# A bidirectional RWKV-7 scan whose value vectors are transposed once, ahead of the scan

## The chip, the core and the metric

The kernel runs on one NeuronCore of a Trainium2 chip. The metric is the device time of one execution in microseconds; the median of three runs of the kernel before is 2909.15 us. The engines are TensorE (PE in the profile, with its weight loads as PEld), VectorE (DVE), ScalarE (ACT), GpSimd (POOL) and SyncE (SP). Each has its own instruction stream, and they meet at semaphores only. DMAs are issued by SP, POOL and, in the changed kernel, ACT.

## What is computed

One layer of a hybrid encoder over 1024 + 256 tokens of width 1024. The part that matters here is the RWKV-7 time mixing: eight heads of size 64, scanned once forwards and once backwards, the two results added. For one direction the reference does, for each token t and head:

```python
Sa = jnp.einsum('bhij,bhj->bhi', S, a_t)
S = S * w_t[:, :, None, :] + Sa[..., None] * b_t[:, :, None, :] + v_t[..., None] * k_t[:, :, None, :]
y = jnp.einsum('bhij,bhj->bhi', S, r_t)
```

`r`, `k` and `v` come from a projection and a token shift. `w`, `a`, `b` and the `k` in use depend on the direction `d`; `v` is the same for both. Differential attention, an output projection, a router with sixteen experts and a final norm follow or lie around it.

## The kernel before

The program is a row of blocks, one behind the other, with all engines meeting between them: input projection and token shift, the feature stage, attention, the scan, the output projection with the norm of the scan's output, the router and the experts, the final norm. The change touches four of them.

**Projection.** The shifted projection lies in SBUF as `zt`, features on partitions and tokens along the row: tiles 0 to 3 are r, 4 to 7 k, 8 to 11 v, then two tiles for the small products. POOL stores the twelve tiles of r, k and v to `feat` in DRAM with one DMA (line 212), 7680 KB.

**Feature stage (lines 434 to 555).** 28 items, seven for each of four tiles f, in this order: kk, sig 0, ic 0, bonus, sig 1, ic 1, gate. For each item PE makes three matmuls of 512, 512 and 256 columns into one of two PSUM sets (banks 0 to 2 or 4 to 6), ACT reads them with one instruction of 1280 columns, and the result is stored to `feat`: by SP for sig, ic and gate (line 443), by POOL for kk and bonus (line 451). kk and bonus also need DVE ahead of PE (lines 526 to 530) and behind ACT (lines 540 to 550). ACT and PE take turns through `pre_psum` and `pset_read`: PE may start item n when ACT has read item n - 2. For kk, ACT takes a square root, for which it loads another table (line 492), and goes back to the sigmoid's table at sig 0 (line 502).

**Scan (lines 835 to 1123).** Ten steps of 128 tokens in two chunks of 64; the two directions go side by side, and each head pair is two 64 x 64 products on the two halves of PE's rows. A step has PE products for the pairs (`bt`, `kt` by `ar`), masks on DVE, a turn of `invT`, five levels that build a triangular inverse, and then two chunk parts (c = 0, 1) with the state. In a level PE makes 64 instructions (`ax`), ACT copies them (line 984), PE makes 128 more (`xax`), and DVE adds them in (lines 1076 and 1078); in levels 2 to 4 DVE also does one of the `rates` instructions of the next step (lines 1022 to 1030, the first of them at line 1024 waits for the next step's inputs). Between `ax` and `xax` of levels 2, 3 and 4 PE turns one operand each from feature rows to token rows, `TOKENS`: v, b and k, for both directions, 64 instructions at a time (line 884 through `turned`), and ACT copies each turned bank to SBUF (line 988). The turned v, `tokv`, is first read in the chunk parts, lines 938 to 940.

**What SP loads in the scan (lines 837 to 853).** For each step five inputs `cin` for each direction, as 512-byte pieces on 128 partitions, once `cin_free` says that DVE has used the last ones (line 1045); then v for each direction into `vb`, as 512-byte pieces, once the v of the step before has been turned (`tok_psum`). SP works through these in order, so `cin` of step g + 1 stands behind v of step g.

**Final norm (lines 1833 to 1873).** ACT, DVE and SP hand tiles on through `rmsf` and `yf_ready`.

Of the kernel before, what the change touches and what calls it, by code (L numbers as in the profile page):

```python
# [8 lines left out]
P = 128  # L9
# [44 lines left out]
def build(nc, tokens, gains, sub_g, w_in, lam_qk, par, w2, a2, g2, w_out, w_router,  # L54
# [6 lines left out]
    ds = bass.ds  # L61

    feat = nc.dram_tensor("feat", (N_FEAT, P, NT), F32).ap()
    resid = nc.dram_tensor("resid", (NT, D), F32).ap()
    h2 = nc.dram_tensor("h2", (NT, D), F32).ap()

    with ExitStack() as ctx:
# [99 lines left out]
        with nc.Block() as block:  # L167
# [41 lines left out]
            @block.gpsimd  # L209
            def _(pool):  # L210
                pool.wait_ge(mix_done, 3 * RT + 2)
                pool.dma_start(feat[0:3 * RT].rearrange("t p n -> p t n"), zt[:, 0:3 * RT, :]).then_inc(z_stored, 16)

            @block.scalar
            def _(act):
# [199 lines left out]
        oba_stored = [sem(f"oba_stored{b}") for b in range(2)]  # L415
        obv_stored = [sem(f"obv_stored{b}") for b in range(2)]
        act_small = sem("act_small")
        lam_dot = sem("lam_dot")

        items = []  # L420
# [13 lines left out]
        with nc.Block() as block:  # L434
# [21 lines left out]
            @block.tensor  # L456
            def _(pe):
                pe.wait_ge(tables_in, 5 * 16)
                for n, (what, f, d, _) in enumerate(items):
                    if what in ("kk", "bonus"):  # L460
                        pe.wait_ge(sq_ready, n_sums[n + 1])
                    if n >= 2:
                        pe.wait_ge(pset_read, n - 1)
                    if n == acts[0]:
                        pe.wait_ge(tanh_done, 1)
                        pe.wait_ge(lora_in, 5 * 16)
                    for o, c in CHUNKS:
                        dst = ps[:, (n % 2) * 2048 + o:(n % 2) * 2048 + o + c]
                        if what in ("kk", "bonus"):
                            ins = pe.matmul(dst, onesbd[:, :], sq[:, n_sums[n] % 2, o:o + c], start=True, stop=True)  # L470
                        elif what == "gate":
                            ins = pe.matmul(dst, g2s[:, f * P:(f + 1) * P], zt[0:GATE, Z_GATE, o:o + c],
                                            start=True, stop=True)
                        else:
                            w = (d if what == "sig" else 2 + d) * RW + f * P
                            ins = pe.matmul(dst, loraw[:, w:w + P], zt[:, Z_LORA, o:o + c], start=True, stop=True)
                    ins.then_inc(pre_psum, 1)

            @block.scalar
            def _(act):  # L480
                act.activation(zt[0:64, Z_LORA, :], zt[0:64, Z_LORA, :], ACT.Tanh)
                act.activation(zt[0:GATE, Z_GATE, :], zt[0:GATE, Z_GATE, :], ACT.Sigmoid).then_inc(tanh_done, 1)
                act.wait_ge(lam_dot, 1)
                act.activation(small[:, 18:20], small[:, 16:18], ACT.Exp).then_inc(act_small, 1)
                for n, (what, f, d, _) in enumerate(items):
                    src = ps[:, (n % 2) * 2048:(n % 2) * 2048 + NT]
                    act.wait_ge(pre_psum, n + 1)
                    if what in ("kk", "bonus"):
                        i = n_sums[n]
                        if i >= 2:  # L490
                            act.wait_ge(obv_full, i - 1)
                        act.activation(tmp[:, i % 2], src, ACT.Sqrt if what == "kk" else ACT.Copy)
                        act.drain().then_inc(root_ready, 1)
                    else:
                        a = n - n_sums[n]
                        if a >= 2:
                            act.wait_ge(oba_stored[a % 2], 16 * (a // 2))
                        if what == "gate":
                            act.copy(oba[:, a % 2], src)
                        else:  # L500
                            first = P_W0 if what == "sig" else P_A0
                            act.activation(oba[:, a % 2], src, ACT.Sigmoid,
                                           bias=pars[:, first + RT * d + f:first + RT * d + f + 1])
                        act.drain().then_inc(oba_full, 1)
                    act.drain().then_inc(pset_read, 1)

            @block.vector
            def _(v):
# [240 lines left out]
        o2 += 2 * W  # L749
        kt = [at(o2 + d * W, NI, C) for d in range(2)]  # L750
        o2 += 2 * W
        vb = [at(o2 + d * W, NI, C) for d in range(2)]
        o2 += 2 * W
        bm = [at(o2 + d * 2 * W, NI, 2, C) for d in range(2)]
        o2 += 4 * W
        km = [at(o2 + d * 2 * W, NI, 2, C) for d in range(2)]
# [24 lines left out]

        cin_in = [sem(f"cin_in{d}") for d in range(2)]
        cin_free = [sem(f"cin_free{d}") for d in range(2)]
        vb_in = [sem(f"vb_in{d}") for d in range(2)]
        zeroed = sem("zeroed")
        cum_ready = [sem(f"cum_ready{d}") for d in range(2)]
        exp_ready = [sem(f"exp_ready{d}") for d in range(2)]
# [14 lines left out]
        u_psum = [sem(f"u_psum{d}") for d in range(2)]  # L802
        y_psum = [sem(f"y_psum{d}") for d in range(2)]
        y_read = [sem(f"y_read{d}") for d in range(2)]
        NTOK = 3
        NPR = NL + 4

        TOKENS = {2: ((0, 0), (1, 0)), 3: ((0, 1), (1, 1)), 4: ((0, 2), (1, 2))}
        assert NL == 5

        STEPS = [(0, T0 // (2 * C), n) for n in range(T0 // (2 * C))] + \
# [23 lines left out]
        with nc.Block() as block:  # L835
            @block.sync
            def _(sp):
                for g in range(NG):
                    for d in range(2):
                        first = tokens_of(g, d)  # L840
                        if g:
                            sp.wait_ge(cin_free[d], g)
                        for q, t in ((0, F_R), (1, F_K), (2, F_KK), (3, F_SIG + RT * d), (4, F_IC + RT * d)):
                            sp.dma_start(cin[d][:, q].rearrange("p (a b) -> p a b", b=2 * C),
                                         feat[t:t + RT, :, first:first + 2 * C].rearrange("t p n -> p t n")
                                         ).then_inc(cin_in[d], 16)
                    for d in range(2):
                        first = tokens_of(g, d)
                        if g:
                            sp.wait_ge(tok_psum[d], NTOK * (g - 1) + 1)  # L850
                        sp.dma_start(flat(vb[d]).rearrange("p (a b) -> p a b", b=2 * C),
                                     feat[F_V:F_V + RT, :, first:first + 2 * C].rearrange("t p n -> p t n")
                                     ).then_inc(vb_in[d], 16)

            @block.gpsimd
            def _(pool):
# [13 lines left out]
            def _(pe):  # L870
# [16 lines left out]
                def step(g):  # L887
# [16 lines left out]
                    for l in range(1, NL + 1):  # L904
# [7 lines left out]
                        for dt, q in TOKENS.get(l, ()):  # L912
                            if q == 0:
                                pe.wait_ge(masks_ready[dt], 3 * g + 3)
                                pe.wait_ge(vb_in[dt], 16 * g + 16)
                            else:
                                pe.wait_ge(tok_read[dt], NTOK * g + q)
                            x = (vb, bt, kt)[q][dt]
                            for i in range(NI):
                                ins = turned(at_bank(dt, 3, i), x[:, i])  # L920
                            ins.then_inc(tok_psum[dt], 1)
# [10 lines left out]
                    for c in range(2):  # L932
                        for d in range(2):
                            pe.wait_ge(state_ready[d], 2 * g + c + 1)
                            if c == 0:
                                pe.wait_ge(tok_read[d], NTOK * (g + 1))
                            for f in range(RT):
                                i = 2 * f + place(d, c)
                                heads(at_bank(d, 3, f), ar[d][par][:, i, 0], state[d][:, f], stop=False)
# [25 lines left out]
            def _(act):  # L965
# [11 lines left out]
                def step(g):  # L977
# [3 lines left out]
                    for l in range(1, NL + 1):  # L981
# [3 lines left out]
                                     packed(bank(4 * d, W // 2), l)).then_inc(prod_ready[d], 1)  # L985
                        for dt, q in TOKENS.get(l, ()):
                            act.wait_ge(tok_psum[dt], NTOK * g + q + 1)
                            act.copy(flat((tokv, tokb, tokk)[q][dt]),
                                     bank(4 * dt + 3)).then_inc(tok_read[dt], 1)
                    for c in range(2):  # L990
                        for d in range(2):
# [563 lines left out]
        with nc.Block() as block:  # L1555
# [178 lines left out]
            def _(v):  # L1734
# [101 lines left out]
        xf_in = sem("xf_in")  # L1836
        XF = [(x_in[0], 16 * (NTT // 2)), (x_in[1], 16 * (NTT // 2)), (x6_in[0], 16 * (NTT // 2)),
              (x6_in[1], 16 * (NTT // 2)), (xf_in, 0)]
        rmsf = sem("rmsf")
        yf_ready = sem("yf_ready")  # L1840
        out_stored = sem("out_stored")

        with nc.Block() as block:
            @block.sync
            def _(sp):
# [3 lines left out]
                    if b == 0:  # L1849
                        sp.dma_start(gf, gains[2:3, :].partition_broadcast(P)).then_inc(tables_in, 16)  # L1850
                for t in range(NTT):
                    sp.wait_ge(yf_ready, t + 1)
                    sp.dma_start(out[t * P:(t + 1) * P, :], xf[:, t]).then_inc(out_stored, 16)
                sp.wait_ge(out_stored, 16 * NTT)

# [1 line left out]
            def _(act):  # L1857
                for t in range(NTT):
# [1 line left out]
                    act.activation(jf, xf[:, t], ACT.Square, accum_out=small[:, t:t + 1])  # L1860
                    act.drain()  # L1861
                    act.activation(small[:, 16 + t:17 + t], small[:, t:t + 1], ACT.Sqrt,  # L1862
                                   bias=cst[:, 0:1], scale=1.0 / D).then_inc(rmsf, 1)

            @block.vector
            def _(v):
                v.wait_ge(tables_in, 9 * 16)
                for t in range(NTT):
                    v.wait_ge(rmsf, t + 1)
                    v.reciprocal(small[:, 32 + t:33 + t], small[:, 16 + t:17 + t])  # L1870
                    v.drain()  # L1871
                    v.scalar_tensor_tensor(xf[:, t], xf[:, t], small[:, 32 + t:33 + t], gf,  # L1872
                                           ALU.mult, ALU.mult).then_inc(yf_ready, 1)


def masks():
# [55 lines left out]
```

## Time and profile before

| | us |
|---|---|
| median of three runs | 2909.15 (2907.29, 2909.15, 2909.81) |
| the profiled execution, first to last instruction (its span) | 2908.7 |
| feature stage in it | 395 to 478 |
| scan in it | 691 to 1293, its ten steps from 722 |
| experts and what follows | to the end |

The profile gives no time for the profiled execution other than its span, which lies between the lowest and the highest of the runs. Busy time counts the union of the instructions of an engine. Matmuls are pipelined, so the distance from one start to the next says more than the length of one. In the rows of a timeline the columns are start in us, length in us, engine, line, operation, output and input, count, and in brackets the idle time of the engine ahead of it and what ended it. PEq, DVEq, ACTq and SPq are the engines' sequencers.

### The profile page before, as it was taken

Reading aid. Unit: us, or ns where it says so; the run is one execution under the profiler, and the core shown is the slowest. Engines: PE = TensorE matmul, PEld = TensorE weight load, DVE = VectorE, ACT = ScalarE, POOL = GpSimd, SP = SyncE. Lnnn points to the kernel's source line nnn. Section 1 sums busy time; section 2 is a strip of 40 time slices with the busy share of each in tenths; the row PEclk is TensorE's granted clock in tenths of the full one; section 3 lists DMA queues with packets and bytes.
Section 4 is the critical chain, followed back from the end, with each engine's and each line's share of the span. In section 5 each row is a group of like instructions: output and inputs, shape, how many; then the busy total and the mean of one; then the engine's idle time right before and its main releaser. Section 6 shows DMA issues by size and latency. Waiting matters only on the chain. (4 is left out here: it accounts for less than half of the span.)

```text
span 2908.7 us, 90329 instructions
## 1 busy us (share of the span) xinstructions
PE 2672.2 (92%) x39296; PEld 2128.5 (73%) x39296; DVE 1926.5 (66%) x3170; ACT 1408.9 (48%) x2125; POOL 297.7 (10%) x251
## 2 busy tenths in 40 slices
PE   5999988996999999997946999999999999999994
PEld 3455544665999999984526888888888888888882
DVE  4244147886555555634258888898888888899872
ACT  3211145774222222222224676667667667667753
POOL 0000000002211221113200010000000110000100
PEclk8999998997999999997977999999999999999997
DMA  3113125003212221125317999999999999999974
GB/s 124 40 43 124 55 101 213 1 1 80 55 48 55 76 55 48 47 84 187 117 58 281 328 320 322 330 338 321 323 331 328 320 326 321 324 346 321 318 263 161
DMA packets 283495, 547.81 MB, mean 188 GB/s; under 512 B 13376, under 2 KB 97088, under 8 KB 283168
## 3 DMA queue, kind: packets, MB, share of 16 engines
q1 hardware_dynamic: 274320, 508.63, 50.1%
q0 software_dynamic: 8848, 34.08, 4.5%
q8 instruction: 295, 4.83, 0.7%
q14 instruction: 32, 0.26, 0.0%
HBM read 490.24 MB, written 52.43 MB: 187 GB/s over the span
## 5 line engine op out<-in xcount | busy, mean ns | idle before, releaser
L1738 DVE SCALAR_TENSOR_TENSOR arena<-arena 128x1024 f16<-128x1024 f32 x768 | 898.2, 1219 | 49.6 <-ACT arena L1683 42.2
L1635 PE MATMUL ps<-arena 128*128 128x160 f16 x12288 | 857.4, 233 | 7.3 <-DVE arena L1773 4.2
L1635 PEld LDWEIGHTS ps<-arena 128*128 128x128 f16 x12288 | 853.8, 98 | 11.0 <-DVE arena L1773 4.6
L1683 ACT ACTIVATE arena<-arena 128x1024 f16<-128x1024 f32 x768 | 760.1, 1049 | 90.8 <-PE ps L1663 90.4
L879 PE MATMUL ps<-arena 64*64 64x32 f32 (+2 forms) x14080 | 500.9, 224 | 22.7 <-DVEq L1044 21.4
L879 PEld LDWEIGHTS ps<-arena 64*64 64x64 f32 x14080 | 481.7, 135 | 28.7 <-DVEq L1044 21.6
L1653 PE MATMUL ps<-arena 128*128 128x512 f16 x1536 | 342.6, 379 | 0.0
L387 PE MATMUL ps<-arena 128*128 128x512 f16 (+1 forms) x1584 | 285.7, 344 | 0.7 <-ACT arena L236 0.7
L1653 PEld LDWEIGHTS ps<-arena 128*128 128x128 f16 x1536 | 145.1, 98 | 176.9 <-DVE arena L1738 6.3
L387 PEld LDWEIGHTS ps<-arena 128*128 128x128 f16 x1584 | 154.9, 98 | 131.8 <-ACT arena L236 1.2
L1704 ACT ACTIVATE arena<-ps 128x160 f32<-128x160 f32 x256 | 77.8, 304 | 258.0 <-PE ps L1635 257.8
L865 POOL TENSOR_TENSOR arena<-arena,lvl 128x512 f32<-128x512 f32 x100 | 123.8, 1277 | 429.0 <-DVEq L1054 428.2
L1076 DVE TENSOR_TENSOR arena<-arena,ps 128x256 f32<-128x256 f32 x80 | 33.7, 421 | 183.2 <-PE ps L879 183.2
L1766 DVE SCALAR_TENSOR_TENSOR arena<-ps,arena 128x160 f32<-128x160 f32 x256 | 82.0, 320 | 102.6 <-ACT arena L1704 101.0
L305 DVE SCALAR_TENSOR_TENSOR arena<-arena 128x1024 f16<-128x1024 f32 x22 | 26.9, 1225 | 181.2 <-ACT arena L241 181.2
L984 ACT COPY arena<-ps 128x256 f32<-128x256 f32 x100 | 37.7, 377 | 203.2 <-PE ps L879 203.2
L241 ACT ACTIVATE arena<-arena 128x1024 f16<-128x1024 f32 x22 | 23.1, 1055 | 217.5 <-PE ps L387 217.5
L1385 PE MATMUL ps<-arena 128*128 128x512 f16 x480 | 108.9, 385 | 13.6 <-POOL arena L1375 13.6
L1585 POOL TENSOR_TENSOR carry<-carry 1x1 f32<-1x1 f32 x16 | 2.9, 183 | 1086.3 <-ACT arena L1721 1086.3
L652 ACT ACTIVATE arena<-arena 128x1024 f32<-128x1024 f32 (+1 forms) x80 | 81.6, 1020 | 44.5 <-DVE arena L702 44.4
L602 PE MATMUL ps<-arena 64*128 64x512 f32 (+1 forms) x288 | 89.3, 635 | 13.3 <-PEq L434 8.6
L1385 PEld LDWEIGHTS ps<-arena 128*128 128x128 f16 x480 | 47.5, 100 | 68.4 <-issue 17.3
(227 smaller groups left out, 2770.2 us busy)
## 6 DMA issues: line engine op xcount, KB each, us to landing
arena<-w_gate SPq DMA_DIRECT2D x128, 1024.0 KB, 6.3
arena<-w_up SPq DMA_DIRECT2D x128, 1024.0 KB, 6.4
arena<-w_down SPq DMA_DIRECT2D x128, 1024.0 KB, 6.9
arena<-feat SPq DMA_DIRECT2D x120, 256.0 KB, 4.6
feat<-arena SPq DMA_DIRECT2D x20, 640.0 KB, 3.0
arena<-w_in SPq DMA_DIRECT2D x21, 512.0 KB, 3.9
arena<-tokens SPq DMA_DIRECT2D x20, 512.0 KB, 4.0
feat<-arena POOLq DMA_DIRECT2D x1, 7680.0 KB, 22.8
```

The costliest lines, as they stand in the source:

```text
L387: ins = pe.matmul(ps[:, b * 2048 + o:b * 2048 + o + c], wb2[:, b, w, k * P:(k + 1) * P], hT2[:, x, k, o:o + c], start=(k == 0 and n == 0), ...
L602: ins = pe.matmul(ps[:, m * T0 + o:m * T0 + o + w], qk[rows, h, t0 + i * P:t0 + (i + 1) * P], qk[rows, HEADS_A + h, t0 + o:t0 + o + w], st ...
L652: act.activation(sc[:, u % 2, m, 0:n], sc[:, u % 2, m, 0:n], ACT.Exp, bias=srow[:, u % NR, m:m + 1], accum_out=srow[:, u % NR, 2 + m:3 + m ...
L865: pool.tensor_tensor(alv[d][:, l - 1], bm[d][:, :, 0], lvl[:, d, l:l + 1, :].broadcast_to([P, NI, C]), ALU.mult).then_inc(lvl_masked[d], 1)
L879: ins = pe.matmul(out[h], lhsT[h], rhs[h], start=start, stop=stop)
L1385: ins = pe.matmul(bank(2 * b + half), ot2[:, b, x, k], wo2[:, k, w, half * 512:(half + 1) * 512], start=(k == 0 and n == 0), stop=(k == KD ...
L1635: ins = pe.matmul(ps[:, o:o + SLOTS], part(4 * c + 2 * w + k // 4, pw) [:, k % 4, f * P:(f + 1) * P], xT2[:, px, k], start=(k == 0 and i = ...
L1653: pe.matmul(bank(2 + half), hid2[:, px, n, 0:CAP0], part(k, pw)[:, f, half * 512:(half + 1) * 512], start=first, stop=last)
L1683: act.activation(split[k % SPLIT][:, q * PW:(q + 1) * PW], ring[k % RING][:, q * PW:(q + 1) * PW], ACT.Copy, scale=W_SCALE).then_inc(w_hi, 1)
L1704: act.activation(sil[:, n % 2], ps[:, (n % 2) * 512:(n % 2) * 512 + SLOTS], ACT.Silu, scale=1.0 / W_SCALE).then_inc(silu_ready, 1)
L1738: v.scalar_tensor_tensor(split[k % SPLIT][:, WCH + q * PW:WCH + (q + 1) * PW], ring[k % RING][:, q * PW:(q + 1) * PW], W_SCALE, split[k % ...
L1766: v.scalar_tensor_tensor(h32[:, n % 2], ps[:, (n % 2) * 512 + SLOTS:(n % 2) * 512 + 2 * SLOTS], 1.0 / W_SCALE, sil[:, n % 2], ALU.mult, AL ...
```

## The change

A new DRAM tensor `vtok` holds v with tokens as rows. In the feature stage, after every other item from 3 to 21, PE turns one tile of 128 tokens with four full 128 x 128 transposes into a free bank (3 or 7), ACT copies the bank to SBUF and issues its store to `vtok`. In the scan v isn't turned any more: SP loads `tokv` from `vtok`, four DMAs for each step and direction (chunk by head half, 64 partitions with four pieces of 256 bytes), after the step before has finished with `tokv` (`y_psum`). `TOKENS` keeps b at level 2 and k at level 4. POOL's store leaves v out. The final norm uses two older semaphores in place of two of its own.

```diff
-                pool.dma_start(feat[0:3 * RT].rearrange("t p n -> p t n"), zt[:, 0:3 * RT, :]).then_inc(z_stored, 16)
+                pool.dma_start(feat[0:2 * RT].rearrange("t p n -> p t n"), zt[:, 0:2 * RT, :]).then_inc(z_stored, 16)
...
+        turned_v = at(E_ + 2 * KD * P, 2, RW)
...
+        V_AFTER = {2 * t + 3: t for t in range(NTT)}
...
+                    if n in V_AFTER:
+                        t = V_AFTER[n]
+                        if t >= 2:
+                            pe.wait_ge(vt_read, t - 1)
+                        for vf in range(RT):
+                            ins = pe.transpose(bank(3 + 4 * (t % 2))[:, vf * P:(vf + 1) * P],
+                                               zt[:, 2 * RT + vf, t * P:(t + 1) * P], ident[:, :])
+                        ins.then_inc(vt_psum, 1)
...
                     act.drain().then_inc(pset_read, 1)
+                    if n in V_AFTER:
+                        t = V_AFTER[n]
+                        act.wait_ge(vt_psum, t + 1)
+                        if t >= 2:
+                            act.wait_ge(vt_stored[t % 2], 16 * (t // 2))
+                        act.copy(turned_v[:, t % 2], bank(3 + 4 * (t % 2)))
+                        act.drain().then_inc(vt_read, 1)
+                        act.dma_start(vtok[t * P:(t + 1) * P, :], turned_v[:, t % 2]).then_inc(vt_stored[t % 2], 16)
+                for b in range(2):
+                    act.wait_ge(vt_stored[b], 16 * (NTT // 2))
...
-        NTOK = 3
+        NTOK = 2
...
-        TOKENS = {2: ((0, 0), (1, 0)), 3: ((0, 1), (1, 1)), 4: ((0, 2), (1, 2))}
+        TOKENS = {2: ((0, 0), (1, 0)), 4: ((0, 1), (1, 1))}
...
                         if g:
-                            sp.wait_ge(tok_psum[d], NTOK * (g - 1) + 1)
-                        sp.dma_start(flat(vb[d]).rearrange("p (a b) -> p a b", b=2 * C),
-                                     feat[F_V:F_V + RT, :, first:first + 2 * C].rearrange("t p n -> p t n")
-                                     ).then_inc(vb_in[d], 16)
+                            sp.wait_ge(y_psum[d], 2 * g)
+                        for h in range(2):
+                            for c in range(2):
+                                sp.dma_start(tokv[d][h * C:(h + 1) * C].rearrange("p (f c) k -> p f c k", c=2)[:, :, c],
+                                             vtok[first + c * C:first + (c + 1) * C, :]
+                                             .rearrange("p (f h k) -> p f h k", h=2, k=C)[:, :, h]
+                                             ).then_inc(tokv_in[d], 16)
...
-                                pe.wait_ge(vb_in[dt], 16 * g + 16)
...
-                            x = (vb, bt, kt)[q][dt]
+                            x = (bt, kt)[q][dt]
...
                                 pe.wait_ge(tok_read[d], NTOK * (g + 1))
+                                pe.wait_ge(tokv_in[d], 64 * g + 64)
...
-                            act.copy(flat((tokv, tokb, tokk)[q][dt]),
+                            act.copy(flat((tokb, tokk)[q][dt]),
...
-                    sp.wait_ge(yf_ready, t + 1)
+                    sp.wait_ge(h6_ready, NTT + t + 1)
```

## Rows read from the trace of the kernel before

**Rows 1.** Busy time of each engine in two stretches: feature stage, then scan steps.
```profile
core 0: us, PE busy (x) PEld busy (x) DVE busy (x) ACT busy (x) POOL busy (x), PEclk, DMA share, GB/s
395.00:478.00 83.00, 64.38 (x168) 32.23 (x168) 65.93 (x34) 52.90 (x42) 5.08 (x8) 0.93 0.57 227
722.00:1293.00 571.00, 562.76 (x17765) 555.33 (x17762) 303.93 (x574) 146.40 (x332) 122.53 (x99) 1.00 0.19 50
```
**Rows 2.** Groups of instructions, 700 to 1300: busy us, mean ns, idle before.
```profile
L884 PE MATMUL ps<-ident,arena 64*64 64x64 f32 x2560 | 83.4, 219 | 0.1
L988 ACT COPY arena<-ps 128x512 f32<-128x512 f32 x60 | 35.2, 586 | 28.4 <-PE ps L884 28.4
```
**Rows 3.** Timeline of PE, levels 1 to 5 of one step.
```profile
1012.92 7.75 PE L879 MATMUL ps<-arena 64*64 64x32 f32 x256
1020.50 2.06 PE L884 MATMUL ps<-ident,arena 64*64 64x64 f32 x64
1022.39 5.88 PE L879 MATMUL ps<-arena 64*64 64x32 f32 x192
1028.10 2.06 PE L884 MATMUL ps<-ident,arena 64*64 64x64 f32 x64
1029.99 5.88 PE L879 MATMUL ps<-arena 64*64 64x32 f32 x192
```
**Rows 4.** Timeline of SP in the scan: cin, then v.
```profile
883.08 7.69 SPq L844 DMA_DIRECT2D arena<-feat  x10
904.87 1.29 SPq L851 DMA_DIRECT2D arena<-feat  x2
941.88 8.94 SPq L844 DMA_DIRECT2D arena<-feat  x10
```
**Rows 5.** Timeline of DVE, and PE's first state product, in the same step.
```profile
885.92 0.40 DVE L1092 TENSOR_TENSOR state<-state,ps 128x256 f32<-128x256 f32 x1
887.49 0.40 DVE L1092 TENSOR_TENSOR state<-state,ps 128x256 f32<-128x256 f32 x1
908.52 0.69 DVE L1024 TENSOR_TENSOR arena<-arena 128x512 f32<-128x512 f32 x1
910.84 0.69 DVE L1024 TENSOR_TENSOR arena<-arena 128x512 f32<-128x512 f32 x1
929.48 0.25 PEld L879 LDWEIGHTS ps<-state,arena 64*64 64x64 f32 x4
```
**Rows 6.** DMA issues of the whole execution: count, KB each, median us to landing.
```profile
arena<-feat SPq DMA_DIRECT2D x120, 256.0 KB, 4.6
arena<-w_in SPq DMA_DIRECT2D x21, 512.0 KB, 3.9
arena<-w_in SPq DMA_DIRECT2D x1, 384.0 KB, 3.7
```
**Rows 7.** Line 844: its DMA issues in ns, then their landing.
```profile
L844 SPq DMA_DIRECT2D arena<-feat x100: 359/530/2789, 691.6 to 1180.7; - x100
DMA to landing us min/median/max: 3.0/4.7/6.9
```
**Rows 8.** Timeline of ACT, one round of the feature stage.
```profile
422.33 1.24 ACT L492 ACTIVATE arena<-ps 128x1280 f32<-128x1280 f32 x1 [1.15 <-PE ps L470]
423.78 1.28 ACT L502 ACT_TABLE_LOAD   x1 [0.22 <-issue]
425.08 1.33 ACT L502 ACTIVATE arena<-ps,pars 128x1280 f32<-128x1280 f32 x1
426.64 1.33 ACT L502 ACTIVATE arena<-ps,pars 128x1280 f32<-128x1280 f32 x1 [0.23 <-PE ps L476]
435.59 1.23 ACT L499 COPY arena<-ps 128x1280 f32<-128x1280 f32 x1 [0.89 <-DMA feat<-arena]
439.39 1.24 ACT L492 ACTIVATE arena<-ps 128x1280 f32<-128x1280 f32 x1 [1.08 <-PE ps L470]
```
**Rows 9.** Timeline of PE and DVE in that round.
```profile
426.65 2.39 PE L470 MATMUL ps<-arena,onesbd 128*128 128x512 f32 x6
436.93 2.42 PE L470 MATMUL ps<-arena,onesbd 128*128 128x512 f32 x6 [1.45 <-DVE arena L528]
424.52 8.15 DVE L542 RECIPROCAL arena<-arena 128x1280 f32<-128x1280 f32 x1
```
**Rows 10.** Transposes of 128 x 128 float32 in attention, timeline of PE.
```profile
503.84 1.06 PE L614 MATMUL ps<-ident,arena 128*128 128x128 f32 x8
```
**Rows 11.** DMA issues of the feature stage by SP and POOL, in ns.
```profile
L443 SPq DMA_DIRECT2D feat<-arena x20: 319/320/351, 409.3 to 471.0; - x20
L212 POOL DMA_DIRECT2D feat<-arena x1: 1270/1270/1270, 271.8 to 271.8; - x1
```
**Rows 12.** Waits of SP, 395 to 480: total us, times, longest.
```profile
SPq L445 <- DMA feat<-arena: 5.9, 1, 5.9
```

More of the change, by code:

```diff
@@ L63, in build @@
     feat = nc.dram_tensor("feat", (N_FEAT, P, NT), F32).ap()
+    vtok = nc.dram_tensor("vtok", (NT, RW), F32).ap()
     resid = nc.dram_tensor("resid", (NT, D), F32).ap()
@@ L417, in build @@
         act_small = sem("act_small")
+        turned_v = at(E_ + 2 * KD * P, 2, RW)
+        vt_psum = sem("vt_psum")
+        vt_read = sem("vt_read")
+        vt_stored = [sem(f"vt_stored{b}") for b in range(2)]
+        V_AFTER = {2 * t + 3: t for t in range(NTT)}
         lam_dot = sem("lam_dot")
@@ L751, in build @@
         o2 += 2 * W
-        vb = [at(o2 + d * W, NI, C) for d in range(2)]
-        o2 += 2 * W
         bm = [at(o2 + d * 2 * W, NI, 2, C) for d in range(2)]
@@ L783, in build @@
         cin_free = [sem(f"cin_free{d}") for d in range(2)]
-        vb_in = [sem(f"vb_in{d}") for d in range(2)]
+        tokv_in = [sem(f"tokv_in{d}") for d in range(2)]
         zeroed = sem("zeroed")
@@ L1838, in build @@
               (x6_in[1], 16 * (NTT // 2)), (xf_in, 0)]
-        rmsf = sem("rmsf")
-        yf_ready = sem("yf_ready")
         out_stored = sem("out_stored")
@@ L1862, in _ @@
                     act.activation(small[:, 16 + t:17 + t], small[:, t:t + 1], ACT.Sqrt,
-                                   bias=cst[:, 0:1], scale=1.0 / D).then_inc(rmsf, 1)
+                                   bias=cst[:, 0:1], scale=1.0 / D).then_inc(rms6_ready, 1)
             @block.vector
@@ L1868, in _ @@
                 for t in range(NTT):
-                    v.wait_ge(rmsf, t + 1)
+                    v.wait_ge(rms6_ready, NTT + t + 1)
                     v.reciprocal(small[:, 32 + t:33 + t], small[:, 16 + t:17 + t])
@@ L1872, in _ @@
                     v.scalar_tensor_tensor(xf[:, t], xf[:, t], small[:, 32 + t:33 + t], gf,
-                                           ALU.mult, ALU.mult).then_inc(yf_ready, 1)
+                                           ALU.mult, ALU.mult).then_inc(h6_ready, 1)
 def masks():
```

## The prediction

> **What bounds the kernel now.** I read the busy time by stretch first. The chain of waits on the page ends in the last few microseconds and says nothing of the stages that the change touches, so each was read by itself. In the 571.00 us from 722 on, which are the ten steps of the scan, PE is busy 562.76 us at a granted clock of 1.00, DVE 303.93, ACT 146.40 and the DMA engines 0.19 of their time [rows 1]. Nothing but PE can bound the steps: an instruction taken from PE's stream shortens them as long as nothing waited beside it. In the feature stage no engine is full (PE 64.38, DVE 65.93, ACT 52.90 of 83.00) [rows 1], and there a loop through three engines sets the pace. Its round lasts from one square root to the next, 439.39 - 422.33 = 17.06 us [rows 8]. The reciprocal alone takes 8.15 of it, and at the round's end PE has been idle 1.45 us, waiting for DVE's operand [rows 9]. So PE has 1.45 us to give in a round.
>
> Then the timeline of PE inside one step. Level 1 has no operand to turn, levels 2 and 3 have one each. From the first turn to the second it is 1028.10 - 1020.50 = 7.60 us for 256 instructions; the 256 that begin at 1012.92, with no turn among them, take 1020.50 - 1012.92 = 7.58 [rows 3]. Both are 29.6 ns an instruction. PE runs at the pace of its instructions with a turn as without one, so a turn is work and not cover for ACT's copy, and level 1 shows that a level without one leaves no hole.
>
> **What the scan loses.** One turn of v, both directions, is 64 instructions: 1022.39 - 1020.50 = 1.89 us from its start to the next work; the turn at 1028.10 gives the same 1.89 [rows 3]. 2560 such instructions in the scan are 40 groups of 64, four a step (one is invT, three are v, b and k) [rows 2]; ten go. 10 x 1.89 = 18.9 us. The 20 of 60 ACT copies that go with them, 586 ns each [rows 2], lie on an engine that waits for PE and are worth nothing. b moves from level 3 to 2 at no cost: it is there earlier, and the place is the one v leaves. What is late next in level 3 is what is late in level 1, namely nothing. The lower bound on the gain is zero, if a turn covers a wait as long as itself, and no loss, since nothing is put in its place in the step; the upper is 19.2, if level 3 came down from 7.60 to 192 x 29.6 ns = 5.68. I take 18.9, from the nearest rows.
>
> **What moves in SP's queue.** v of step g used to be loaded when v of the step before had been turned, at 904.87; now it waits until PE has finished the step before. Behind this wait stands cin of step g + 1, ten DMAs, which used to go at 883.08, before the end of that step [rows 4]. The last products of the step are out for direction 0 at 885.92 and for direction 1 at 887.49, where DVE reads them [rows 5]. Eight v DMAs at SP's median of 0.53 us an issue [rows 7] are 4.2 us: 885.9 + 4.2 = 890.1. Ten cin take 7.69 to 8.94 us [rows 4], so direction 0's five are issued by 894.6 and direction 1's by 899.1. With a landing of 4.7 us, at most 6.9 [rows 7], they are there at 899.3 (at most 901.5) and 903.8 (906.0). Their first reader is line 1024 in level 2, at 908.52 and 910.84 [rows 5]. That leaves 9.2 and 7.0 us by medians, 7.0 and 4.8 by the longest landing: no cost, but the cover for direction 1 has shrunk from 910.84 - (883.08 + 7.69 + 4.7) = 15.4 us to 7. tokv itself is wanted at 929.48 [rows 5], some 35 us after its issue; PE's new wait, behind which stands all of the chunk part, costs nothing.
>
> The trace has no load of 256-byte pieces. In the steps a packet of 512 bytes takes 0.19 x 571 x 16 engines / (50 GB/s x 571 us / 512 B = 55,800 packets) = 31 ns [rows 1]. One step's v is 2048 packets, 128 an engine: 2.0 us at half of that, 4.0 at the same, 7.9 at twice. A load in 384-byte pieces landed in 3.7 us, where 512 KB in 512-byte pieces took 3.9 [rows 6], so I take the same time for a packet, 4.0 us, which SP's 4.2 us of issue cover. Twice would bring cin at 903.0 and 907.5 by medians, still in time.
>
> **What the feature stage gains.** Forty transposes, ten groups of four. Eight take 1.06 us in attention [rows 10], so four take 0.53 on PE. For each group ACT copies 128 x 512 out of PSUM, 0.59 [rows 2], drains (two drains show as 0.22 [rows 8], so 0.11) and issues a DMA. ACT issues none before; SP takes 0.32 for one like it, POOL 1.27 [rows 11]. I take SP's, the same kind of sequencer-issued store into DRAM: 1.02 us for a group; the ends are 0.59 and 1.97. Walk through the round of f = 1, which has four groups, after kk, ic 0, sig 1 and gate:
> - After the square root the copy goes ahead of the table load, so sig 0 moves from 425.08 to 426.10. PE may start bonus when sig 0 is read: from 426.65 [rows 9] to 427.67. The transposes behind ic 0 fall into that wait; those behind sig 1 add 0.53. Gate's matmuls, which ended at 436.93 - 1.45 = 435.48 [rows 9], end at 437.03, its ACT copy at 438.3.
> - The group behind gate keeps ACT until 439.4, the table load until 440.7. Only then can the next square root start, which was at 439.39: with 0.1 for the hand-over, +1.4 us.
>
> The round of f = 0 has two groups and f = 2 has three, none of them next to the square root. By the same walk PE is done before DVE wants it and the table 0.3 us before the root: +0. In the last round one group lies behind the root and pushes sig 0, bonus and so the last gate by 1.02, and SP waits 5.9 us for the last stores [rows 12], so the end moves with it: +1.0. The ten stores share the DMA engines with stores that ACT already waits for, 0.89 us at gate [rows 8]: 256 KB at 227 / 0.57 = 398 GB/s [rows 1] are 0.66 us, and I allow one collision on the path: +0.6. Sum +3.0. With 0.59 for a group all but a few tenths hides: 0. With 1.97 ACT is full: a round's own work is 2 x 1.24 + 4 x 1.33 + 1.23 + 2 x 1.28 = 11.6 [rows 8] and seven drains of 0.22, 13.1 in all, so four groups make 21.0 and three 19.0 against 17.06, +3.9 and +1.9; the first round gives 0.8 and the last 2.0, with the collision 9.2. ACT's wait for the store two tiles before (8 us earlier) and for all stores at the end costs nothing, and neither does PE's wait for ACT's copy two tiles before.
>
> Rows show four transposes of this size in 0.53 us [rows 10]. The Trainium skill (TensorE: Matmul & The Clock Gate, Part 4: PE-mode transpose) gives about 275 ns for one 128 x 128 in a kernel, in bfloat16. At that price a group would be 1.1 us, PE would be late by 0.55 in the rounds of f = 1 and 2, and the sum would be 1.1 us higher. The rows have it in float32 and in a stream, and I go by them.
>
> **The other edits.** POOL's store loses a third of 7680 KB at 272 us, beside matmuls that run on; zero. The semaphores of the final norm have the same order; zero.
>
> **Sum.** 2908.7 - 18.9 + 3.0 = 2892.8. The profiled span is 0.45 below the median of the runs, so 2893.2 for a median. A difference of 0.2%, 5.8 us, is about what a measurement of this kernel can tell from none: below 2903.3 is faster, above 2915.0 slower.
>
> **Rivals.**
> - *The feature stage pays more*, 9.2 in place of 3.0: 2908.7 - 18.9 + 9.2 + 0.45 = 2899.5. For it speaks that the price of a DMA issue on ACT is not in the trace; against it, that SP's twenty stores all take 0.32 to 0.35 [rows 11]. Chance 0.14.
> - *Half of each turn was cover*, for ACT's copy of the prod operands or DVE's `rates` in level 3: 9.5 gained, 2902.7. Level 1 speaks against it, but it has no `rates`. Chance 0.12. With all of it cover, 2912.2, no change: 0.05.
> - *cin comes late*: SP's eight v DMAs take longer than 885.9 + x leaves room for. cin of direction 1 lands at 885.9 + x + 9.0 + 4.7, and DVE wants it at 910.84 with PE's next level behind it, so it decides from x = 11.2 us. Each further us costs one us in eight steps (cin of steps 2 to 9 stands behind such a wait). From x = 13.2 it has eaten the 15.9 us. Were each of the eight only to start when the one before has landed, at the 3.0 us of the quickest load [rows 7], x = 24, and 12.8 x 8 = 102 us: 2995. Against it: SP issued ten loads in 7.69 us whose landing takes 4.7 each, so they overlap [rows 4, 7]. Chance 0.06, any time above 2915 in it. The Trainium skill (DMA: Bandwidth & Descriptors, Specifications) says that transfers under 512 B fall to read-modify-write; the 384-byte load shows no sign of it, no run here has 256.
>
> **How the numbers follow.** The forecast holds 0.63. It reaches from 2888 (20 off, nothing paid) to 2897. The range reaches on to the first two rivals: 2887 to 2903. Faster: 0.63 + 0.14 + about half of 0.12 = 0.83. Same: the other half and 0.05 = 0.11. Slower: 0.06.
>
> **What would show it.** Right: 1920 instructions at line 884's place in the scan in place of 2560; level 3 lasting 5.7 us on PE instead of 7.6; steps 1.9 us shorter; the scan's steps at about 552 us; cin's issue starting 7 us later against the step, and no DMA wait on DVE at `rates`; the feature stage at 86 us, with the longest round that of f = 1. Wrong: DVE waiting for `feat` in level 2; idle time on PE in level 3; DMA issues on ACT near 1 us; a feature stage beyond 92 us.

## The result and the profile after

The changed kernel takes 2933.26 us (median of four runs, 2931.41 to 2935.41) where the kernel before took 2908.22 in the same comparison: ratio 1.0086, 95% interval 1.0072 to 1.0100. It is slower by 25 us; 16 us faster had been forecast, and the range ended at 2903. The profiled execution has a span of 2929.2 us, 20.5 above that of before.

The stretch of the scan's steps, each engine's busy time, the granted clock of PE, the DMA share (answers to [rows 1]):

```profile
724.00:1314.00 590.00, 571.94 (x17142) 564.75 (x17138) 304.28 (x575) 134.54 (x312) 122.83 (x100) 0.95 0.19 48
```

PE has some 640 matmul instructions fewer, as meant, and yet the stretch has grown from 571 to 590 us. The granted clock has fallen from 1.00 to 0.95. The feature stage accounts for 1.7 us of growth: from its first square root to ACT's first instruction behind the stage it takes 478.90 - 404.26 = 74.64 us, before 478.19 - 405.26 = 72.93. The scan's first load is issued 2.0 us later (693.53 for 691.56), as the stage began 1.0 us earlier and attention behind it took 1.3 us longer; both differ by as much between the other kernels of this text, whose code there is the same. (The expectations below take the whole 2.0 for the stage.)

SP's queue in one step (answers to [rows 4]):

```profile
950.41 5.67 SPq L875 DMA_DIRECT2D arena<-vtok  x8
956.13 8.15 SPq L866 DMA_DIRECT2D arena<-feat  x10
```

The order is the one that was forecast: v after the end of the step, cin behind it. Now PE in this step, to be read against [rows 3]:

```profile
952.07 7.62 PE L904 MATMUL ps<-arena 64*64 64x64 f32 x144
959.53 2.10 PE L909 MATMUL ps<-ident,arena 64*64 64x64 f32 x64
961.46 4.39 PE L904 MATMUL ps<-arena 64*64 64x32 f32 x145
968.05 6.07 PE L904 MATMUL ps<-arena 64*64 64x32 f32 x110 [2.19 <-issue]
...
973.98 3.61 PE L909 MATMUL ps<-ident,arena 64*64 64x64 f32 x62
...
977.46 11.64 PE L904 MATMUL ps<-arena 64*64 64x32 f32 x382
988.94 2.06 PE L909 MATMUL ps<-ident,arena 64*64 64x64 f32 x64
```

Three things stand in these rows. In level 1 PE stops for 2.19 us after 145 instructions (64 of `ax`, 64 of the first `xax`, 17 of the second), in the middle of a group that waits for no semaphore, and no engine is named for it ("issue"). From 968.05 to about 977 it runs at half pace: 110 instructions in 6.07 us are 55 ns each, and the turn takes 977.46 - 973.98 = 3.5 us where it took 1.89. That is the lower of the two levels of its clock, 1.2 GHz and not 2.4: the clock granted in this stretch is 0.50.

```profile
968.05:977.40 9.35, 9.35 (x177) 9.35 (x178) 0.75 (x2) 1.33 (x3) 3.54 (x3) 0.50 0.03 7
```

And behind that, level 3 does what was forecast: 988.94 - 977.46 = 11.48 us for the 384 instructions between the two turns (382 of them on record), 29.9 ns each, with no hole where v's turn was.

All standstills of PE in the scan's steps for which no engine is named (us in total, times, longest), and the clock by step in four of them (columns as in [rows 1]):

```profile
PE ps L904 <- issue: 11.2, 9, 2.5
...
834.00:890.20 56.20, 55.29 (x1735) 54.47 (x1732) 32.30 (x61) 13.80 (x32) 12.38 (x10) 1.00 0.23 60
950.40:1012.40 62.00, 59.25 (x1734) 58.62 (x1732) 32.28 (x61) 13.81 (x32) 12.36 (x10) 0.92 0.22 55
1135.50:1193.30 57.80, 56.67 (x1734) 55.91 (x1731) 32.28 (x61) 13.81 (x32) 12.38 (x10) 0.97 0.22 59
1193.30:1255.00 61.70, 59.70 (x1734) 59.01 (x1732) 31.99 (x61) 13.80 (x32) 12.36 (x10) 0.92 0.22 54
```

In the kernel before (its line for the standstills, and one of its steps) there were 0.9 us of them in three, and 1.00 in every full step:

```profile
PE ps L879 <- issue: 0.9, 3, 0.4
941.90:999.90 58.00, 57.05 (x1800) 56.31 (x1796) 32.31 (x60) 15.01 (x35) 12.38 (x10) 1.00 0.22 58
```

In the changed kernel the step whose only such stop is 0.36 us takes 56.2 us, the one with a stop of 0.51 takes 57.8, and the six with a stop of over 1 us take 60 to 64. In the last step, behind whose v no cin stands, PE has no such stop. (Both kernels also wait 5.5 us in ten for a semaphore of DVE in the chunk parts.)

What does PE wait for in the middle of a group? For its instructions. PE's program in the scan is written out without a loop, and it arrives by DMA while it runs: queue q8 of the profile. In the steps of the kernel before its row in the DMA view is (packets, MB, share of the engines):

```profile
q8 instruction: 140, 2.29, 1.7%
```

That is 16 KB a packet, for 17,920 matmuls with their weight loads in the scan (ten steps of 1792; some are missing from the record), 128 of them for each. In a level 128 last 128 x 29.6 ns = 3.8 us; in the pairs ahead of it, 144 of which take 7.6 us, some 6.8. The DMA view of the changed kernel of two stretches, first 957.2 to 965.4, then 965.4 to 969:

```profile
q1 hardware_dynamic: 4062, 1.98, 92.1%
q14 instruction: 1, 0.01, 0.3%
issues: line engine op xcount, KB each, median us to landing
arena<-feat SPq DMA_DIRECT2D x9, 256.0 KB, 5.1
```

```profile
q1 hardware_dynamic: 1336, 0.66, 74.5%
q8 instruction: 1, 0.02, 2.1%
```

For 8.2 us no packet of q8 begins, while q1, SP's loads (the tail of v and cin), holds 92% of the engines' time. The next packet begins between 965.5 and 965.7 (at 965.59 in the trace):

```profile
q8 instruction: 1, 0.02, 37.5%
```

In quiet parts of a step a packet begins mostly after 115 to 135 further matmuls of PE. This one begins 254 matmuls after the one before it, which began at 956.96; 128 had been made at 961.9, so it came an estimated 3.7 us late. PE stops at 968.05 - 2.19 = 965.86 and goes on at 968.05, 2.5 us after the packet began. This lag holds everywhere: the steps of all eleven kernels of this text have 53 stops for which no engine is named, and 52 of them end 2.2 to 2.9 us after a packet of q8 begins (the last 3.4). PE's waits for a semaphore of DVE in the same traces end anywhere from 0.0 to 4.0 us after one. So what ends these stops is the arrival of instructions.

The place of the stop wanders as the ends of 128-instruction blocks would. From the step at 770 to the one at 1193 PE stops, counted from the turn of `invT`, after 109, 163, 91 and 218, 145, 73, 128, 182 and 110 instructions. From step to step that is 54 or 55 more, or 72 or 73 less, the same thing in a count by 128 to within one (and 218 - 91 = 127). A semaphore would stop it at the same instruction each time. Two of these stops:

```profile
845.04 4.92 PE L904 MATMUL ps<-arena 64*64 64x32 f32 x163
850.31 3.01 PE L904 MATMUL ps<-arena 64*64 64x32 f32 x93 [0.36 <-issue]
```

```profile
1084.93 3.87 PE L904 MATMUL ps<-arena 64*64 64x32 f32 x128
1090.32 7.04 PE L904 MATMUL ps<-arena 64*64 64x32 f32 x128 [1.52 <-issue]
```

In the kernel before the same burst of cin ran from 883 to 895 [rows 4], over the end of the chunk part and the pairs. There too no q8 packet begins from 884 to 890, but a block of the pairs lasts long enough.

```profile
q1 hardware_dynamic: 2958, 1.47, 87.8%
```

So theory T: the change put the burst where PE uses up its program quickest.

### The profile page after: what moved, and what is told of

It reads as the page before. It is cut to its first block and busy times, and to the rows that moved or that the text cites. A ratio compares the mean times of both kernels' runs of the same rounds, so it can differ in the third digit from the quotient of the medians.

```text
span 2929.2 us, 89189 instructions
## 1 busy us (share of the span) xinstructions
PE 2684.8 (92%) x38696; PEld 2141.7 (73%) x38696; DVE 1926.8 (66%) x3170; ACT 1402.7 (48%) x2115; POOL 296.8 (10%) x251
## 5 line engine op out<-in xcount | busy, mean ns | idle before, releaser
L904 PE MATMUL ps<-arena 64*64 64x32 f32 (+2 forms) x14080 | 517.3, 228 | 33.4 <-DVEq L1069 22.1
L904 PEld LDWEIGHTS ps<-arena 64*64 64x64 f32 x14080 | 497.5, 140 | 39.2 <-DVEq L1069 22.3
```

Of the source, the lines that this page charges most:

```text
L904: ins = pe.matmul(out[h], lhsT[h], rhs[h], start=start, stop=stop)
```

## The experiments

Four rivals were tried against T: R1, the 256-byte pieces of v clog the DMA engines wherever they run; R2, the missing turn or the feature stage is the cause; cin simply comes too late for DVE; and R4, the loads' writes hinder PE and not its instruction fetch. The runs below part T from the first three; R4 is parted from it by the traces, as shown above.

**1. cin ahead of v.** The changed kernel, SP's order alone put back:

```diff
+                inputs(0)
+                values(0)
+                inputs(1)
+                for g in range(1, NG):
+                    if g + 1 < NG:
+                        inputs(g + 1)
+                    values(g)
```

(`inputs` and `values` are the two loops of the changed kernel, each with its own wait.)

> The changed kernel with one edit: in SP's queue the inputs cin of step g + 1 go ahead of the v loads of step g, so that cin is issued before the end of a step again, as in the kernel before. Theory T: what cost the time is when the cin burst runs. Put behind the v loads, it keeps the DMA engines full while PE is in level 1, where PE uses up its instruction stream quickest; the fetch of PE's next 16 KB of instructions comes late, PE stands still for up to 2.5 us and then runs at the lower clock for some 9 us. T expects no such standstill, or one only in a few steps, and 2908.2 + 2.0 (feature stage, from the trace) - 18.9 = 2891, up to 2897 since v's loads now come last and reach to the start of level 1. Rival R1: the 256-byte pieces of v clog the DMA engines wherever they stand; it expects 2915 to 2933. Rival R2: taking the turn out of level 3 or the new feature stage is the cause; it expects no change from 2933.

Measured: 2895.11 us, ratio to before 0.9948 (0.9932 to 0.9965); PE stops once, for 0.7 us, and the clock in the steps is 1.00. The 256-byte pieces are all there, and so is the feature stage: R1 and R2 fail as the main cause.

**2. The late wait in the kernel before.** One line:

```diff
-                            sp.wait_ge(tok_psum[d], NTOK * (g - 1) + 1)
+                            sp.wait_ge(y_psum[d], 2 * g)
```

> The kernel before with one edit: SP's wait ahead of the v loads is for the end of the step before (y_psum), as in the changed kernel. The v loads are still two of 512-byte pieces for each step, and PE still turns v. cin of the next step stands behind them. T expects PE standing still in level 1 of steps 2 to 9 and the lower clock behind it, though less than in the changed kernel, as the v loads take SP 1.3 us and not 6: 2915 to 2945. R1 (256-byte pieces) and R2 (level 3, feature stage) expect no change: 2906 to 2911.

Measured: 2930.19 us, 1.0081 (1.0050 to 1.0112). This kernel has nothing of the change but the place of v's loads, and it loses 20 us by the medians. PE stops five times (3.7 us), the clock falls to 0.97.

**3. v early, in two buffers.**

```diff
-                            sp.wait_ge(y_psum[d], 2 * g)
+                            sp.wait_ge(tok_psum[d], NTOK * (g - 1) + 1)
...
-                                sp.dma_start(tokv[d][h * C:(h + 1) * C].rearrange("p (f c) k -> p f c k", c=2)[:, :, c],
+                                sp.dma_start(tokvs[g % 2][d][h * C:(h + 1) * C].rearrange("p (f c) k -> p f c k", c=2)[:, :, c],
```

> The changed kernel with two buffers for the turned v, so that its loads need not wait for the end of the step before: they go, in the same 256-byte pieces, when PE has turned b in level 2 of the step before, as v's loads did in the kernel before, and cin goes before the end of the step again. T expects 2890 to 2897. R1 expects the standstill to move with the v loads, to levels 2 and 3, and 2915 or more. R2 expects 2933.

Measured: 2895.61 us, 0.9946 (0.9926 to 0.9965). In the profiled run one step still fell to the lower clock (62.1 us from cin to cin against 55.5 to 56.5), with stops of at most 0.4 us. All four stops lie at the end of v's loads or within 4 us behind them; so loads of v in levels 2 and 3 aren't quite free.

**4. cin late, v far away.** As 3, with cin held until the first pairs are masked:

```diff
                             sp.wait_ge(cin_free[d], g)
+                        if g >= 2 and d == 0:
+                            sp.wait_ge(masks_ready[0], 3 * (g - 1) + 2)
```

> As the kernel with two buffers for v (v loaded early, in level 2 of the step before), but SP holds cin of steps 2 to 9 until DVE has masked the first pairs of the running step, which is about when the changed kernel issues it. So cin runs late with no v load near it. T expects the standstill in level 1 and the lower clock back in most of the eight steps: 2915 to 2940. R1 expects no standstill, 2891 to 2900, since no 256-byte piece is near; if the data simply came too late, DVE would show a wait for feat at rates.

Measured: 2923.02 us, 1.0060 (1.0043 to 1.0078). PE stops twelve times for 8.9 us. Ten of these stops, 8.3 us, lie ahead of the step's v loads, with no 256-byte piece near; two short ones (0.20 and 0.38 us) lie in and just behind them. DVE waits for `feat` nowhere in the steps. The 27 us between 3 and 4 come from the place of the cin burst: nothing else was edited.

**5. v in pieces of 1 KB, order as in the change.** `vtok` becomes (2, NT, 256), ACT's copy sorts by head half, and the load is

```diff
+                        for h in range(2):
+                            sp.dma_start(tokv[d][h * C:(h + 1) * C].rearrange("p (c f) k -> p c (f k)", c=2),
+                                         vtok[h, first:first + 2 * C, :].rearrange("(c p) w -> p c w", c=2)
+                                         ).then_inc(tokv_in[d], 16)
```

> The changed kernel, with its order in SP's queue, but v stored so that one head half of a token is 1 KB in a row, and loaded in pieces of 1 KB with two DMAs for each step and direction in place of four of 256-byte pieces. T: the v loads take SP some 2.7 us and not 6, so the cin burst runs about 3 us earlier, as in the kernel before with the late wait; some standstills stay: 2895 to 2925, with 5 to 35 us of low clock in the scan in place of 65. R1 (256-byte pieces as the cause) expects no standstill and 2891 to 2894.

Measured: 2919.62 us, 1.0036 (1.0022 to 1.0051). v takes SP 3.6 us and not 5.7, and 14 us of the loss go, but the stops stay (six, 5.1 us). At the lower clock the steps spend 48 us, more than the 5 to 35 that T gave. R1 as the whole cause is out again; how long v holds the burst back matters: against the same kernel with cin early the loss is 20 us where v takes SP 2.7 us (experiment 2), 28 with 3.6 (5 against 6) and 41 with some 6 (the change against 1), each by medians and relative to the runs of the kernel before beside it.

**6. Both edits,** the diffs of 1 and 5 together.

> Both edits that should help: cin ahead of v in SP's queue and v in pieces of 1 KB. T expects 2888 to 2894, by 0 to 4 us below the order alone (2895), as the v loads end earlier and none reaches into level 1. If the size of the pieces doesn't matter once cin goes first, it is the same as the order alone.

Measured: 2891.72 us, 0.9938 (0.9921 to 0.9954), the fastest kernel here, 18 us below the one before; PE stops for nothing of this kind, and the clock stays at 1.00.

**7. The feature stage alone,** ahead of the scan of the kernel before, which undoes the diff's edits in the scan and lets POOL store v again (the final norm keeps its new semaphores):

```diff
-                pool.dma_start(feat[0:2 * RT].rearrange("t p n -> p t n"), zt[:, 0:2 * RT, :]).then_inc(z_stored, 16)
+                pool.dma_start(feat[0:3 * RT].rearrange("t p n -> p t n"), zt[:, 0:3 * RT, :]).then_inc(z_stored, 16)
```

> The feature stage of the changed kernel (transposes, ACT copies, stores to vtok) with the scan of the kernel before, which still loads v from feat and turns it; vtok isn't read. The prediction's term of the feature stage alone: 3.0 us, in the trace of the changed kernel 2.0. T expects 2908 + 2 to 3 = 2910 to 2913. If the feature stage is what costs the time (R2), 2930.

Measured: 2911.69 us against 2909.78, ratio 1.0010 (0.9998 to 1.0021): some 3 us by the ratio, with an interval from -0.6 to +6.1, and 1.9 by the medians. So the feature stage, one half of R2, is out. Its other half, the missing turn, is out by 1, 3 and 6, which lack that turn too and are fast.

**8. No v in the scan** after the first step (built on the order of 1):

```diff
-                    for d in range(2):
+                    for d in range(2 if g == 0 else 0):
                         first = tokens_of(g, d)
...
-                                pe.wait_ge(tokv_in[d], 64 * g + 64)
+                                pe.wait_ge(tokv_in[d], 64)
```

> The changed kernel with the v loads of steps 2 to 10 left out (the v of the first step is used again), so SP issues cin alone, before the end of the step. It shows what is left when no v load runs in the scan: T expects 2889 to 2893, which is 2908.2 + 2.0 - 18.9 = 2891.3. What e1_order, at 2895, stands above it is what v's loads still cost there.

Measured: 2891.71 us, 0.9940 (0.9920 to 0.9959), the same as 6: there the v loads cost nothing that can be measured.

**9. cin late, at most three loads in flight.** As 4, each load with a semaphore of its own:

```diff
+                            m = 5 * d + n - 3
+                            if g >= 2 and m >= 0:
+                                sp.wait_ge(cin_q[m], cin_0[m] + 16 * g + 16)
```

> The kernel with cin held until the first pairs are masked and v loaded early (2923), with one edit: from step 2 on SP issues each of the ten cin loads only when the one three before it has landed, so at most three are in flight where up to six were. The bytes, their place in the step and their pieces are the same. T says that the fetch of instructions is late because it stands behind the loads in flight: with three, a load should land in some 3 to 4 us and not 5 to 6, which is about what PE needs to use up 16 KB in a level; it expects most of the standstill gone and 2892 to 2908, with a DVE wait for feat of up to 2 us a step if the last loads come too late. Rival R4, that it isn't the fetch but the load's writes that hinder PE in level 1 whatever stands in the queue, expects 2915 to 2930 as before.

Measured: 2912.02 us, 1.0010 (0.9992 to 1.0029). It is 11 us below 4 by the medians but misses the 2892 to 2908 that T gave: a load still takes 4.1 us to land (4.7 in 4), SP's ten loads take 11.4 to 12.7 us instead of some 8, and eleven stops remain (6.3 us). Its time doesn't part T from R4. The traces do: PE stands still, the stops follow the blocks of the program, and these eleven too end 2.4 to 2.9 us after a packet of q8 begins (one 3.4). Why a packet begins late beside a burst, in a queue or by a later request, no run here shows; none took the fetch itself away.

The steps of the scan in experiments 1, 2, 3, 4, 5, 6, 8 and 9, in this order, one row for each kernel (columns as in [rows 1]):

```profile
725.00:1277.00 552.00, 544.79 (x17160) 537.55 (x17156) 305.23 (x575) 134.55 (x312) 123.70 (x100) 1.00 0.21 52
```

```profile
722.00:1308.00 586.00, 575.08 (x17758) 567.90 (x17755) 303.92 (x574) 146.20 (x332) 122.25 (x99) 0.97 0.19 48
```

```profile
725.00:1284.00 559.00, 550.45 (x17156) 543.06 (x17152) 304.99 (x575) 134.65 (x312) 123.48 (x100) 0.99 0.20 51
```

```profile
727.00:1301.00 574.00, 558.69 (x17164) 551.21 (x17160) 305.24 (x575) 134.54 (x312) 123.70 (x100) 0.97 0.20 50
```

```profile
723.00:1300.00 577.00, 565.16 (x17146) 558.04 (x17142) 304.65 (x575) 134.67 (x312) 123.04 (x100) 0.96 0.19 49
```

```profile
726.00:1276.00 550.00, 543.04 (x17148) 536.08 (x17144) 304.73 (x575) 134.52 (x312) 123.16 (x100) 1.00 0.20 51
```

```profile
723.00:1273.00 550.00, 543.26 (x17148) 536.18 (x17144) 304.74 (x575) 134.53 (x312) 123.18 (x100) 1.00 0.16 43
```

```profile
722.00:1301.00 579.00, 566.44 (x17160) 558.72 (x17156) 304.68 (x574) 134.53 (x312) 123.63 (x100) 0.96 0.19 50
```

Where PE has no stop or one, the clock is 1.00 and the stretch 550 to 552 us; with four stops or more it is 0.99 to 0.96 and 559 to 579, and 586 in experiment 2, which has v's turn in it. With v's turn and the early cin, [rows 1] had 571.

## Why the prediction was wrong

**The step that failed** is "What moves in SP's queue", with its "no cost, but the cover for direction 1 has shrunk from 910.84 - (883.08 + 7.69 + 4.7) = 15.4 us to 7". It asked who reads the moved loads, and there it was right: in the steps of the changed kernel DVE never waits for `feat`. It didn't ask what else uses the DMA engines at the new time. The page of the kernel before had a queue of 295 instruction packets, 4.83 MB, and PE's work in the scan is a long program without a loop; a burst at 92% of the engines over the level that uses up a packet in 3.8 us was the collision to look for. What it cost follows from the steps: from 769.94 to 1255 eight of them take 60.6 us each, where 57.8 (before, from 767.9 to 1230) - 1.9 = 55.9 had been due: 8 x 4.7 = 38 us, 11.2 of them in the nine stops and, by difference, 27 behind them at the lower clock. The term that the prediction put at nothing was the largest of all. With the feature stage's 1.7 that is 1.7 - 18.9 + 38 = +21, and the spans differ by 20.5.

**The slower rival** named the right edit, cin behind the v loads, and the wrong price: it charged the lateness of the data, from x = 11.2 us on. x was 5.5 to 6.7, and 4.2 had been reckoned. The loss began far below the point from which it was to decide, by another mechanism.

**v's turns as pure work** held. Level 3 closed up, and the steps went from 571 to 550 us in experiments 6 and 8: 21 us and not 18.9, of which 0.9 are the three stops that the kernel before had. The feature stage takes back some two.

**The feature stage** held in part: +1.7 in the profiled execution (1.7 to 2.1 in the nine kernels that have it, each from the first square root to the end of the stage) for 3.0. ACT's issue of a store is 0.33 us, and the group next to the square root holds ACT for 423.88 - 422.79 = 1.09, for 1.02. The round of f = 1 grew from 17.06 to 439.88 - 421.33 = 18.55 us (+1.5 for +1.4), that of f = 2 not at all. The last round cost 0.2 and not 1.0: the last gate came 1.1 later, counted from that round's root (14.38 us for 13.26), but the stage ended 7.6 us behind it and not 8.5; why stays open. For the collision, 0.6 in the sum, nothing is left.

```profile
421.33 1.24 ACT L506 ACTIVATE arena<-ps 128x1280 f32<-128x1280 f32 x1 [0.33 <-PE ps L476]
422.79 0.59 ACT L525 COPY arena<-ps 128x512 f32<-128x512 f32 x1 [0.23 <-issue]
423.47 0.33 ACTq L527 DMA_DIRECT2D vtok<-arena  x1
423.88 1.28 ACT L516 ACT_TABLE_LOAD   x1 [0.50 <-issue]
...
438.17 0.33 ACTq L527 DMA_DIRECT2D vtok<-arena  x1
438.58 1.28 ACT L506 ACT_TABLE_LOAD   x1 [0.50 <-issue]
439.88 1.24 ACT L506 ACTIVATE arena<-ps 128x1280 f32<-128x1280 f32 x1
```

**The size of v's pieces** was rightly held to be cheap: 1 KB in their place changes 2895 to 2892 once cin goes first, within what these runs can tell. A packet of 256 bytes takes 18.6 ns in the changed kernel's scan, one of 512 bytes 30.9 (means over the trace), where the prediction took the same time for both.

With the order of experiment 1 the time is within 2 us of the forecast of 2893 (2895.11): all terms but the zero for SP's queue were near, the scan's gain two too small and the feature stage's cost one too large.

## What to carry to other kernels

When a DMA moves, look at everything that the engines it runs on carry at the new time, and not only at its reader. A long program without loops is itself a stream of loads: find its queue on the page, work out how long one packet of it lasts in each part of the program, and keep bursts away from the parts that use it up quickest. An idle time named "issue" in the middle of a group, at a place that wanders from round to round, is the mark of it, and surer still that it ends at one and the same distance behind a packet of that queue (2.2 to 2.9 us here). And in a queue that works in order, put the request that can go first ahead of the one whose wait ends last.

## What the runs showed of the hardware

- A stop of PE costs more than itself. After 26 of the 31 stops of 0.5 us and more in these traces the granted clock fell to the lower level, for some 3 to 14 us, and the steps of the changed kernel lost more to that (some 27 us) than to the stops (11.2 us in nine). The length of the stop doesn't settle it: one of 0.36 us at 850 left the clock alone, one of 1.17 us in experiment 4 did too, and behind one of 0.33 us in experiment 3 it fell. What does stays open.
- PE's instructions come by DMA, 16 KB a packet, and it goes on 2.2 to 2.9 us after a packet that it stood still for has begun. Beside a burst of loads 8.6 us passed between two packets (956.96 to 965.59), where a level used one up in 3.8, while the loads themselves landed in 5.1. The Trainium skill (DMA: Bandwidth & Descriptors, Queues, rings and completion order) says that an engine goes round its queues packet by packet, by which one would expect a short wait. The estimate of 3.7 us late doesn't bear that out, but the trace shows only when a fetch begins and not when it was asked for, so it doesn't decide.
- A 64 KB load in 256-byte pieces landed in 2.6 us (median), one of 128 KB in 1 KB pieces (experiment 5) in 2.8. By the packets' own means, 18.6 ns for 256 bytes against 30.9 for 512, small pieces cost a fifth more for each byte and not double.
